# Seven products of half size for the first gating mix, both value stages and the latent attention's output gate

**Trace summary.** One profiled execution on the slowest core, in us unless ns is written; L12 is line 12 of the kernel. 1 busy time (PEld: TensorE's weight loads), 2 busy tenths in 40 slices (PEclk: granted clock), 3 DMA queues, 4 the chain that ended last, 5 costly groups with the idle time before them and its releaser, 6 DMA issues.

```text
span 5145.9 us, 71999 instructions
## 1 busy us (share of the span) xinstructions
PE 4683.8 (91%) x29226; PEld 3011.1 (59%) x29226; DVE 2401.3 (47%) x4204; ACT 1250.7 (24%) x2309; POOL 663.1 (13%) x894
## 2 busy tenths in 40 slices
PE   7987798889999999999989856899898999999998
PEld 3555645544588444555545545898654555456687
DVE  2447845655566121334364296455524444322443
ACT  2223413420021020212011174222112444301240
POOL 0014400000000000110000041665100000000100
PEclk9999999999999999999989967999999999999999
DMA  4322141134222211323113366344211101021222
GB/s 152 102 78 91 43 179 59 42 119 166 95 75 90 79 44 42 110 93 108 37 49 100 114 211 221 96 117 110 64 54 42 37 28 37 21 94 66 73 87 82
DMA packets 152499, 451.23 MB, mean 88 GB/s; under 512 B 73200, under 2 KB 73456, under 8 KB 130800
## 3 DMA queue, kind: packets, MB, share of 16 engines
q1 hardware_dynamic: 128464, 350.91, 20.1%
q0 software_dynamic: 22848, 92.29, 5.1%
q10 hardware_dynamic: 864, 3.47, 0.2%
HBM read 377.42 MB, written 69.21 MB: 87 GB/s over the span
## 4 chain that ended last, share of the span: by engine, by line
PE 66%; issue 9%; DVE 9%; POOLq 5%; PEld 4%; DVEq 2%; DMA 2%; ACT 2%; POOL 1%; PEldq 0%; SPq 0%; ACTq 0%
PE psum L389 26%; PE psum L1706 23%; PE psum L2097 5%; PEld psum L389 4%; POOLq L3183 2%; POOLq L3181 2%; PE psum L714 2%; PE psum L2493 1%; DVE sbuf L1229 1%; PE psum L2684 1%; PE psum L2685 1%; PE psum L2656 1%; DVE sbuf L2831 1%; PE psum L1167 1%; PE psum L761 1%
## 5 line engine op out<-in xcount | busy, mean ns | idle before, releaser
L389 PE MATMUL psum<-sbuf 128*128 128x512 f32 (+2 forms) x4512 | 1697.0, 534 | 40.6 <-DMA sbuf<-w_mod 23.1
L389 PEld LDWEIGHTS psum<-sbuf 128*128 128x128 f32 (+1 forms) x4512 | 845.6, 189 | 848.9 <-issue 808.3
L1706 PE MATMUL psum<-sbuf 128*128 128x256 f32 (+1 forms) x4816 | 1227.6, 415 | 38.4 <-POOLq L4101 12.6
L1706 PEld LDWEIGHTS psum<-sbuf 128*128 128x128 f32 x4816 | 913.1, 190 | 348.4 <-issue 49.3
L3793 PE MATMUL psum<-sbuf 64*64 64x64 f32 (+1 forms) x10752 | 424.6, 237 | 26.9 <-SPq L3702 19.0
L3793 PEld LDWEIGHTS psum<-sbuf 64*64 64x64 f32 x10752 | 411.2, 138 | 43.0 <-SPq L3702 21.1
L2097 PE MATMUL psum<-sbuf 128*128 128x512 f32 x640 | 280.7, 600 | 18.1 <-issue 18.1
L631 DVE CUSTOM_DVE_ANT_0 sbuf<-sbuf 128x1024 f32<-128x1024 f32 x160 | 196.2, 1226 | 137.2 <-DMA sbuf<-w_side 101.7
L2097 PEld LDWEIGHTS psum<-sbuf 128*128 128x128 f32 x640 | 122.7, 192 | 176.0 <-issue 175.0
L1802 DVE SCALAR_TENSOR_TENSOR sbuf<-psum,sbuf 128x256 f32<-128x256 f32 (+2 forms) x168 | 78.8, 483 | 299.9 <-PE psum L1706 298.8
L3918 ACT ACTIVATE sbuf<-psum 128x256 f32<-128x256 f32 (+3 forms) x384 | 128.6, 368 | 360.4 <-PE psum L3793 299.3
(11 more groups left out here) (334 smaller groups left out, 5265.1 us busy)
## 6 DMA issues: line engine op xcount, KB each, us to landing
sbuf<-w_side POOLq DMA_DIRECT2D x128, 512.0 KB, 3.9
sbuf<-w_sgu_uz SPq DMA_DIRECT2D x32, 1088.0 KB, 5.0
sbuf<-terms SPq DMA_DIRECT2D x115, 256.0 KB, 2.7
sbuf<-w_up SPq DMA_DIRECT2D x22, 1024.0 KB, 4.8
sbuf<-w_merge SPq DMA_DIRECT2D x8, 2560.0 KB, 8.9
sbuf<-w_mla_head SPq DMA_DIRECT2D x16, 1152.0 KB, 5.0
sbuf<-w_sgu_v SPq DMA_DIRECT2D x8, 2048.0 KB, 7.7
sbuf<-w_sgu_out SPq DMA_DIRECT2D x8, 2048.0 KB, 7.8
```

Source lines behind the costliest of these rows:

```text
L389: last = nc.tensor.matmul(out, w, x, start=(n == 0), stop=(n == len(pairs) - 1))
L1706: last = nc.tensor.matmul(out, w, x, start=(i == 0 and n in Seven.OPENS), stop=(i == len(pairs) - 1), skip_group_check=True)
```

**Starting point.**

| what | us |
|---|---|
| time before, median of 3 runs | 5139.42 (5138.26 to 5141.28) |
| the profiled execution: its own time, its span | 5147.7, 5145.9 |
| PE busy (matmul) | 4683.8, 91% of the span |
| DVE busy, ACT busy | 2401.3, 1250.7 |
| value stage of layer 0: first and last matmul | 1890.75 to 2059.1 |
| mix of layer 0: engines released, first matmul, next stage's first matmul | 2061.2, 2067.8, 2434.4 |
| output gate of the attention: first and last matmul | 4477.6 to 4588.0 |
| value stage of layer 3: first and last matmul | 4708.6 to 4821.0 |

**Computes.**

```python
def sgu_mixer(h, w_in, gain, w_s, b_s, w_out):
    u, v, z = jnp.split(h @ w_in, 3, axis=-1)
    u = jax.nn.gelu(u)
    v = rms_norm(jax.nn.gelu(v), gain)
    vc = v.reshape(bsz, length // SGU_CHUNK, SGU_CHUNK, SGU_GROUPS, SGU_GROUP_W)
    mixed = jnp.einsum('gpq,bcqgd->bcpgd', w_s, vc) + b_s.T[:, :, None]
    s = u * mixed.reshape(bsz, length, SGU_WIDTH)
    return (s * jax.nn.silu(z)) @ w_out
...
            o_l = mla_latent_attention(q_l, k_l, v_l, k_c, v_c, cos, sin)
            x = x + gate * ((o_l * jax.nn.silu(z_l)) @ mla_w_out[j])
```

**Modification.** Three places go to the seven-product form. `SguValues` takes two token tiles against the halves of a 512-column weight tile: 12 steps (layer 0) or 8 steps (layer 3) of 28 matmuls over 256 columns. The four weight sums of the first tile and the four sums of the first two token tiles are made by VectorE inside the norm that runs ahead (`early`, `middle`). Gelu then works in place in SBUF, on what ScalarE copied and VectorE added. `SguMix` is gone: `SguMixSeven` also serves layer 0, with half width 384, and takes the side work over; its weight-side sums move into the unused ends of the two weight slots. `GateO` takes feature tiles in pairs, eight steps of 28 matmuls over 256 columns. In layer 0 latent and context activations now lie in one array. Of the diff, the removed bodies of `SguValues`, `SguMix` and `GateO` are left out (they stand above), and so are those parts of the new `GateO` that repeat the ones of `SguMixSeven`.

```diff
--- before.py
+++ after.py
@@ -244,7 +244,7 @@
...
-    a["w_mla_z"] = tiles(w[:, QR + KVR + ROPE:])
+    a["w_mla_z"] = tile_pairs(w[:, QR + KVR + ROPE:])
...
@@ -672,7 +672,7 @@
...
-        self.middle = None
+        self.early = self.middle = None
...
@@ -769,15 +769,17 @@
                 v.tensor_scalar(factor, job["scale"], 1.0, None, ALU.add)
             else:
                 v.scalar_tensor_tensor(factor, job["scale"], 1.0, job["gain"], ALU.add, ALU.mult)
-        for n, job, i, cols, first in self.pieces():
+        if self.early:
+            self.early(dve)
+        for done, (n, job, i, cols, first) in enumerate(self.pieces()):
             if first:
                 dve.wait_ge(self.rooted, n + 1)
                 v.reciprocal(self.inv[n][:, cols], self.rms[n][:, cols])
                 dve.drain()
             v.scalar_tensor_tensor(job["out"][:, i, cols], job["x"][:, i, cols], self.factor[n][:, i:i + 1], self.inv[n][:, cols],
                                    ALU.mult, ALU.mult).then_inc(self.scaled, 1)
-            if self.middle and n == 0:
-                self.middle(dve, i)
+            if self.middle:
+                self.middle(dve, done)
 
 
 PAD = T + 3
@@ -2068,200 +2070,194 @@
 class SguValues(Stage):
+    HALF = KD // 2
+    WIDTH = 2 * P
     def __init__(self, chip, layer, nt, norm):
         super().__init__(chip)
         self.nt, self.norm = nt, norm
+        self.rounds = nt // 2
+        norm.early, norm.middle = self.first_terms, self.first_sums
         self.w = Weights(chip, f"w_sgu_v{layer}", 4, 4 * D)
...
+        self.h = chip.view(A_HL, KD, nt * P)
         self.v = chip.view(SGU_V, KG, nt, P)
...
+        self.junk = chip.view(at, 4, P)
...
+        self.b_sums = {n: chip.view(at + i * self.HALF * self.WIDTH, self.HALF, self.WIDTH) for i, n in enumerate(Seven.TERMS)}
...
         self.w.load(sp)
+    def a(self, q):
+        return lambda i, k: self.h[:, self.HALF * k:self.HALF * k + self.HALF, self.WIDTH * q + P * i:self.WIDTH * q + P * i + P]
+    def round_sums(self, q):
+        return {n: x[:, :, P * q:P * q + P] for n, x in self.a_sums.items()}
+    def b(self, tile):
+        w = self.w.view(tile % 2, KD, 512)
+        return lambda k, j: w[:, self.HALF * k:self.HALF * k + self.HALF, self.WIDTH * j:self.WIDTH * j + self.WIDTH]
+    def quarter(self, tile, q, i, j):
+        return self.v[:, 4 * tile + 2 * j:4 * tile + 2 * j + 2, 2 * q + i]
+    def steps(self):
+        for g in range(4 * self.rounds):
+            yield g, g // self.rounds, g % self.rounds
+    def a_sum(self, dve, q, n):
+        first, second, op = Seven.a_operands(n, self.a(q), self.round_sums(q))
+        dve.wait_ge(self.norm.shifted, 2 * KD * q + 2 * KD if q < 2 else 5 * KD)
+        self.nc.vector.tensor_tensor(self.round_sums(q)[n], first, second, op).then_inc(self.a_ready, 1)
+    def b_sum(self, dve, tile, n):
+        first, second, op = Seven.b_operands(n, self.b(tile), self.b_sums)
+        self.w.landed(dve, tile // 2, tile % 2)
+        self.nc.vector.tensor_tensor(self.b_sums[n], first, second, op).then_inc(self.b_ready, 1)
+    def all_sums(self, dve, q):
+        self.a_sum(dve, q, 5)
+        dve.drain()
+        self.a_sum(dve, q, 6)
+        self.a_sum(dve, q, 7)
+        dve.drain()
+        self.a_sum(dve, q, 3)
+    def first_terms(self, dve):
+        self.b_sum(dve, 0, 5)
+        dve.drain()
+        self.b_sum(dve, 0, 6)
+        self.b_sum(dve, 0, 7)
+        dve.drain()
+        self.b_sum(dve, 0, 4)
+    def first_sums(self, dve, done):
+        if done == 2 * KD - 1:
+            self.all_sums(dve, 0)
     def tensor(self, pe):
...
+        for g, tile, q in self.steps():
+            self.w.landed(pe, tile // 2, tile % 2)
+            for n in Seven.ORDER:
+                if n in Seven.SUMS:
+                    if tile == 0:
+                        pe.wait_ge(self.a_ready, 4 * q + Seven.SUMS.index(n) + 1)
+                    w = self.round_sums(q)[n]
+                else:
+                    i, k = Seven.A_PLAIN[n]
+                    if tile == 0 and q < 2:
+                        pe.wait_ge(self.norm.shifted, KD * (2 * q + i) + self.HALF * k + self.HALF)
+                    elif tile == 0:
+                        pe.wait_ge(self.norm.shifted, 5 * KD)
+                    w = self.a(q)(i, k)
+                if n in Seven.B_PLAIN:
+                    x = self.b(tile)(*Seven.B_PLAIN[n])
+                else:
+                    x = self.b_sums[n]
+                    if q == 0:
+                        pe.wait_ge(self.b_ready, 4 * tile + Seven.TERMS.index(n) + 1)
+                if n == 1 and g >= 2:
+                    pe.wait_ge(self.first, 4 * (g - 1))
+                if n == 2 and g >= 2:
+                    pe.wait_ge(self.added, 3 * (g - 1))
+                if n in (6, 7, 3):
+                    pe.wait_ge(self.first, 4 * g + (6, 7, 3).index(n) + 1)
+                if n == 4:
+                    pe.wait_ge(self.added, 3 * g + 2)
+                seven_products(self.nc, self.chip.bank(Seven.bank(g, n), self.WIDTH), [(w[:, k], x[:, k]) for k in range(self.HALF)], n
+                               ).then_inc(self.products_done, 1)
     def scalar(self, act):
...
+        a = self.nc.scalar
+        def activate(g, tile, q):
+            act.wait_ge(self.added, 3 * g + 3)
+            for i in range(2):
+                v = self.v[:, 4 * tile:4 * tile + 4, 2 * q + i]
+                a.activation(v, v, ACT.Gelu_apprx_tanh).then_inc(self.activated, 1)
+        before = None
+        for g, tile, q in self.steps():
+            for i, n in enumerate(Seven.ORDER):
+                if n in Seven.COPIED:
+                    act.wait_ge(self.products_done, 7 * g + i + 1)
+                    bank = self.chip.bank(Seven.bank(g, n), self.WIDTH).rearrange("p (m f) -> p m f", f=P)
+                    a.activation(self.quarter(tile, q, *Seven.RESULT[n]), bank, ACT.Copy).then_inc(self.first, 1)
+                if n == 5 and before:
+                    activate(*before)
+            before = g, tile, q
+            if q == self.rounds - 1:
+                act.sem_inc(self.w.used(tile % 2), 1)
+        act.wait_ge(self.first, 4 * (g + 1))
+        activate(*before)
     def vector(self, dve):
...
+        v = self.nc.vector
+        def add(g, tile, q, i, n):
+            quarter = self.quarter(tile, q, *Seven.RESULT[n])
+            dve.wait_ge(self.products_done, 7 * g + i + 1)
+            dve.wait_ge(self.first, 4 * g + {2: 1, 7: 3, 3: 2}[n])
+            bank = self.chip.bank(Seven.bank(g, n), self.WIDTH).rearrange("p (m f) -> p m f", f=P)
+            v.tensor_tensor(quarter, quarter, bank, ALU.add).then_inc(self.added, 1)
+        def square(g, tile, q, i):
+            x = self.v[:, 4 * tile:4 * tile + 4, 2 * q + i]
+            dve.wait_ge(self.activated, 2 * g + i + 1)
+            dve.drain()
+            v.tensor_tensor(self.junk, x, x, ALU.mult)
+            dve.drain()
+            v.tensor_reduce(one(self.sums, tile)[:, 2 * q + i:2 * q + i + 1], self.junk.rearrange("p m f -> p (m f)"), AX.X, ALU.add)
+        before = None
+        for g, tile, q in self.steps():
+            turn = q == self.rounds - 1 and tile < 3
+            add(g, tile, q, 1, 2)
+            if tile == 0 and q + 1 < self.rounds:
+                self.all_sums(dve, q + 1)
+            if turn:
+                dve.wait_ge(self.products_done, 7 * g + 4)
+                self.b_sum(dve, tile + 1, 5)
                 dve.drain()
...
+            add(g, tile, q, 4, 7)
+            if turn:
+                self.b_sum(dve, tile + 1, 6)
+                self.b_sum(dve, tile + 1, 7)
+            add(g, tile, q, 5, 3)
+            if before:
+                for i in range(2):
+                    square(*before, i)
+            if turn:
+                dve.wait_ge(self.products_done, 7 * g + 7)
                 dve.drain()
...
+                self.b_sum(dve, tile + 1, 4)
+            before = g, tile, q
+        for i in range(2):
+            square(*before, i)
+class SguMixSeven(Stage):
+    HALF = KD // 2
     def __init__(self, chip, layer, j, nt, side):
         super().__init__(chip)
...
+        self.j, self.layer, self.side = j, layer, side
+        self.t, self.nt = nt * P, nt
         self.width = self.t // 2
         self.w = Weights(chip, f"w_sgu_uz{layer}", KG, 17 * P)
         self.h = chip.view(A_HL, KD, self.t)
@@ -2273,8 +2269,9 @@
         at += SGU_G * P
         self.b_sums = {n: chip.view(at + i * self.HALF * self.width, self.HALF, self.width) for i, n in enumerate(Seven.TERMS)}
         at += 4 * self.HALF * self.width
-        self.a_sums = {n: chip.view(at + i * self.HALF * P, self.HALF, P) for i, n in enumerate(Seven.SUMS)}
-        assert at + 4 * self.HALF * P <= A_END
+        assert at <= SIDE and 2 * KG * P + 2 * self.HALF * P <= WSLOT
```

(233 more changed lines are left out.)

4 lines of the change are left out of this document (2 added, 2 removed).

**After the run.** Change in run time: -1.2%.

The changed kernel takes 5082.17 us (median of 4 runs, 5072.53 to 5089.16) where the kernel before took 5140.35 us (4 runs); the ratio is 0.9884, 95% interval 0.9864 to 0.9904. It is 58 us faster. The way was forecast; the amount was not: 5082 us lies 12 us above the top of the range. The profiled execution is the quickest of the four: 5072.53 us, span 5070.7 us. That of the kernel before took 5147.7 us, more than any of the four it is compared with, so the two traces differ by 75 us and the medians by 58.

A forecast was written before the change was run, and what follows sets the result against it. PE was taken to bound all four changed places; savings of 17 + 11 + 46 + 10 = 84 us from 5139 gave 5055, put at 5056 us for small waits, 8 times in 10 between 5046 and 5070.

The forecast's parts named there:

- fewer matmul columns on PE: All four changed places: PE time goes by columns, so seven half-size products cost about seven eighths of eight.
- a feature tile: Layer 0 mix: a tile goes from about 22.5 to 19.4 us; 16 tiles save 49, less 3 back: 46 us.
- VectorE keeps up in the mix: Layer 0 mix: VectorE needs about 14 of the 19.4 us of a tile, so it keeps up.
- The feared case: Layer 0 mix: VectorE falls behind, every product waits for its add, 7 us a tile or 112 us, ending near 5165.
- The start of the value stages: Two products at once, the third waits for ScalarE's copy behind norm shifts, pushed back some 3.5 us; PE restarts at low clock.
- Layer 0: Value stage of layer 0: 12 steps, 145 us against 168; after the bad start and longer tail, 17 us saved.
- The output gate: Attention output gate: 8 steps, 97 us against 110, less 3 us for first sums and longer tail: 10 us saved.
- Layer 3's value stage: Value stage of layer 3: 8 steps, 97 us against 112.4, about 11 us saved.
- The step that failed: Whole kernel: only the four changed stages were summed, 84 us saved; every other stage was put at nothing.

**Why the changed kernel came out 58 us faster and not 84.**

**The main cause of the gain: fewer matmul columns on PE, which bounds all four changed stages.** With the plain-product mix of layer 0 put back the changed kernel took 5121.8 us and not 5077.9: this mix is 44 of the 66.5 us by which the changed kernel was ahead of the kernel before when both were run again (5077.9 and 5144.4). The busy PE time of this mix fell from 357.8 to 315.5 us, the stage from 373.0 to 328.5. The forecast took a feature tile from 22.5 to 19.4 us and gave 3 us back at the ends, 46 us in all; the tile came every 19.43 us and the stage gained 44.5. The largest part of the shortfall that the runs explain is 11.7 us in a stage that the change does not touch; it follows below as the step that failed.

**VectorE keeps up in the mix: right.** The forecast put its work at 14 of 19.4 us in a tile; in the stage it was busy 209.6 of 328.5 us, 13.1 us for each of 16 tiles, side reductions included, and PE's groups of 56 matmul records stayed at 18.09 us with only the mix between them. The feared case, every product waiting for its add at a price of 112 us, did not come. (The forecast put it near 5165 us; 5056 + 112 is 5168.)

**The start of the value stages: right in kind.** The forecast said that PE does two products early, then stands behind ScalarE's copy (L2196), which is queued behind the norm's shifts, and starts again at the low clock. The timeline of the changed kernel (idle time and releaser in brackets) shows the wait, with 16 records, two products, ahead of it:

```profile
1876.27 3.62 PE L1708 MATMUL psum<-sbuf 128*128 128x256 f32 x16
1891.84 0.37 ACT L2196 ACTIVATE sbuf<-psum 128x256 f32<-128x256 f32 x1
1892.35 13.02 PE L1708 MATMUL psum<-sbuf 128*128 128x256 f32 x48 [12.46 <-ACT sbuf L2196]
```

From 1892.4 to 1898.0 us the granted clock was 0.57, so mostly the lower of its two levels (1.2 GHz), and 1.00 after that. Layer 0 gained 16.9 us, forecast 17. The output gate gained 11.5, forecast 10.

**Layer 3's value stage: a term that was sized too high.** Forecast 11 us, measured 6.4. At the full clock 8 steps of 12.1 us would gain 15.4 us on the 112.4 of before. The products took 100.2 us and not 97 (3.6 us of them early, 96.6 after the wait), so they gained 12.2: PE had stood idle 9.7 us ahead of the restart, and in the first 6 us after it ran at a granted clock of 0.52, nearly all at the lower level (1.2 GHz), with 15 records and not the 28 that 6 us hold at 0.216 us each:

```profile
4645.93 19.34 PE L1708 MATMUL psum<-sbuf 128*128 128x256 f32 x75 [9.71 <-ACT sbuf L2196]
```

```profile
4646.00:4652.00 6.00, 6.00 (x15) 4.81 (x16) 2.90 (x5) 0.39 (x1) 0.00 (x0) 0.52 0.00 0
4652.00:4660.00 8.00, 8.00 (x39) 6.99 (x38) 0.84 (x2) 1.15 (x3) 0.00 (x0) 1.00 0.00 0
```

That wait is 3.2 us longer than the 6.55 us of the kernel before, and PE's idle time at the end grew from 2.3 to 5.0 us, since VectorE squares the last two steps' four token tiles (6 us of work) behind the last add: 12.2 - 3.2 - 2.7 is 6.3. The first row is of the kernel before, the others of the changed one:

```profile
4823.22 3.71 PE L1706 MATMUL psum<-sbuf 128*128 128x256 f32 x16 [2.26 <-DVEq L4101]
```

```profile
4740.79 0.42 DVE L2213 TENSOR_TENSOR sbuf<-sbuf,psum 128x256 f32<-128x256 f32 x1 [1.30 <-PE psum L1708]
4741.31 0.69 DVE L2219 TENSOR_TENSOR sbuf<-sbuf 128x512 f32<-128x512 f32 x1
...
4746.66 0.69 DVE L2221 TENSOR_REDUCE sbuf<-sbuf 128x1 f32<-128x512 f32 x1
4747.49 7.05 PE L1708 MATMUL psum<-sbuf 128*128 128x256 f32 x24 [5.00 <-DVEq L4204]
```

**The step that failed: all else was taken to stay as it was.** The forecast was a sum over the four changed stages, 17 + 11 + 46 + 10, and put every other stage at nothing without a reason. That sum was near, 84 against 79.3 us. But the stage that makes the RWKV terms, with not a line changed, went from 220.4 to 232.1 us. The change put 394 more PE instructions ahead of it, and so moved the boundaries, one every 256 PE instructions, at some of which PE stood still in this stage until the next piece of its program was there. The stops grew from six and 16.9 us to eight and 35.0 us. Of these 18.1 us the waits for ScalarE, VectorE and the stage's end took up 13.2 (53.4 to 45.9, 14.3 to 9.9, 8.7 to 7.4), and PE's busy time grew by 6.9 us (118.9 to 125.8), with a granted clock of 0.65 in the stage and not 0.68: 18.1 - 13.2 + 6.9 = 11.8 us. What lowered the clock was not tried apart. That the place of the boundaries does this is shown from both sides. With 118 idle PE instructions added to the changed kernel, so that the remainder of the count by 512 is the old one, the stage took 220.6 us and the kernel 5057.7. That this lies beside the forecast of 5056 is in part luck: it is 86.7 us ahead of the kernel before, more than the 79.3 of the changed stages, and the rest lies in the RWKV scan, a stage of 519 to 526 us whose length varies from trace to trace. With 394 added to the kernel before, the stage took 232.4 us and the kernel 5157.2 and not 5144.4.

The Trainium skill, "Runtime: NRT & Kernel Launch", section "Instruction fetch mechanics", says that the sequencer fetches its program in blocks of 16 KiB, 256 instructions, while it executes the current one, and that crossing a boundary is "mostly hidden". The trace agrees in the size (packets of 16384 bytes, one for each 256 PE instructions) and in most of the run: outside the terms stage only 2 of the changed kernel's boundaries show a stop of 1 us or more that nothing else in the profile explains. In the terms stage it does not agree, with eight stops of 3.1 to 5.5 us.

What is left. 79.3 - 11.7 is 67.6 us, and when both kernels were run again the changed one was 66.5 us ahead; the 58 us of the first comparison lie 9 us below. Of the 26 us between forecast and first measurement, 11.7 are thus the terms stage, 4.7 the terms of the sum and 9 unexplained; without the 11.7 the kernel would have come to 5070.5 us, at the upper end of the range. The RWKV scan alone differed by 7 us between traces, two of the same changed kernel among them (520.5 and 526.1 us), so this is taken for spread, which was not tried further and is not shown. Open is also why the instruction packet starts 0.1 us ahead of the stop in one place of the turn and 2 to 3 us behind it in the other. That it waits behind data packets, since the DMA engines were 0.97 busy or more ahead of all but the last stop, is only argued: the changed kernel's last stop took 3.1 us with the DMA engines 0.32 busy ahead of it, and a kernel with that traffic taken away was not run.

**What to carry to other kernels.**

Where PE bounds a stage and its record times go by columns, seven half-size products cost 7/8 of eight as computed; size the ends with care: the first copy's place in ScalarE's queue and the last step's elementwise work. A sum over the changed stages is not the whole forecast: in a long unrolled program a change of PE's instruction count moves the boundaries at which it fetches its program in every later stage, and here a stage of 1984 tiny matmul records with the DMA engines 0.65 to 0.69 busy lost 12 us by it. After such a change look for "issue" waits at steps of 256 in PE's instruction count, and try idle instructions in a place where PE waits anyway; here 118 of them took 12.7 us off the stage and 20 us off the kernel, of which 7 lie in the unsteady scan.

**What the runs showed of the hardware.**

PE's program comes in DMA packets of 16384 bytes, one for each 256 PE instructions (237 packets for 60806). In the stage of tiny matmuls PE stopped at some of these boundaries for 2.3 to 5.5 us, and went on 2.2 to 2.9 us after the packet's start. The stops lie mostly 512 instructions apart, since there PE passes two boundaries within 2 to 3 us (it runs through some 340 instructions in 2.6 us) and the packet for the second starts 1.8 to 5.0 us after the first. At the end of the stage the changed kernel has two stops 256 apart, though 15 us lie between them. In the scan stage, with a DMA share of 0.39 and some 96 boundaries, only two stops of the changed kernel reach 1 us (1.4 and 1.7 us).
